# Decode softmax in four tiles, with its sums moved into the attention

**Profile.** One profiled execution on the slowest core, in us unless ns is written; L12 is line 12 of the kernel. 1 busy time (PEld: TensorE's weight loads), 2 busy tenths in 40 slices (PEclk: granted clock), 3 DMA queues, 4 the chain that ended last, 5 costly groups with the idle time before them and its releaser, 6 DMA issues. The chain is left out here.

```text
span 3806.8 us, 44892 instructions
## 1 busy us (share of the span) xinstructions
PE 3324.9 (87%) x14087; PEld 1795.8 (47%) x14087; DVE 2084.7 (55%) x3066; ACT 1047.5 (28%) x2520; POOL 120.7 (3%) x221
## 2 busy tenths in 40 slices
PE   2999999999269888999888499999999999667799
PEld 1444444444134333333333276767767767412343
DVE  1778887888447776887786043443444434313211
ACT  1111111110145554554463122223222322103111
POOL 0000000000010000000000000000000000000000
PEclk8999999999679999999999699999999999877899
DMA  5566666665155644645555500000000000425232
GB/s 212 173 194 195 193 201 197 195 203 178 67 158 182 195 134 152 184 143 178 160 164 169 195 12 11 22 11 11 22 11 11 22 11 12 22 77 155 95 110 73
DMA packets 243054, 448.06 MB, mean 118 GB/s; under 512 B 38529, under 2 KB 69249, under 8 KB 241850
## 3 DMA queue, kind: packets, MB, share of 16 engines
q1 hardware_dynamic: 222602, 412.12, 35.9%
q0 software_dynamic: 5696, 18.88, 1.4%
q10 hardware_dynamic: 14592, 15.24, 1.2%
HBM read 390.16 MB, written 55.99 MB: 117 GB/s over the span
## 5 line engine op out<-in xcount | busy, mean ns | idle before, releaser
L523 PE MATMUL ep_PJ<-ep_w,ep_xT 128*128 128x512 f32 x1792 | 781.9, 595 | 10.4 <-ACT ep_xT L383 10.4
L523 PEld LDWEIGHTS ep_PJ<-ep_w,ep_xT 128*128 128x128 f32 x1792 | 337.5, 190 | 420.3 <-issue 413.9
L1734 PE MATMUL mb_B<-ml_w,mp_xT 128*128 128x512 f32 x1024 | 446.4, 594 | 0.0
L444 DVE TENSOR_TENSOR ep_kpage<-ep_kpage,ep_q_bc 128x1024 f32<-128x1024 f32 x256 | 311.5, 1217 | 128.9 <-DMA ep_kpage<-in_cache_k_dram 128.6
L1007 ACT ACTIVATE at_vpage<-at_vpage,g_scores 128x64 f32<-128x64 f32 x1008 | 253.1, 338 | 262.3 <-DMA at_vpage<-in_cache_v_dram 262.3
L452 DVE TENSOR_REDUCE g_scores<-ep_kpage 128x1024 f32 (+1 forms) x256 | 311.6, 1217 | 11.5 <-DVE ep_kpage L444 3.3
L1103 DVE TENSOR_TENSOR at_acc<-at_acc,at_vpage 128x1024 f32<-128x1024 f32 x240 | 293.7, 1224 | 18.3 <-ACT at_vpage L1007 8.8
L1734 PEld LDWEIGHTS mb_B<-ml_w,mp_xT 128*128 128x128 f32 x1024 | 192.0, 190 | 230.1 <-issue 229.6
L1050 DVE TENSOR_REDUCE at_mpart<-at_S 128x2 f32<-128x1024 f32 (+3 forms) x160 | 170.3, 1065 | 220.2 <-PE at_S L1172 132.1
L1747 PE MATMUL mb_B<-mp_xT,ml_w 128*128 128x128 f32 x2048 | 252.3, 289 | 0.0
L1747 PEld LDWEIGHTS mb_B<-mp_xT,ml_w 128*128 128x128 f32 x2048 | 249.8, 205 | 0.0
(11 more groups left out here) (447 smaller groups left out, 3613.6 us busy)
## 6 DMA issues: line engine op xcount, KB each, us to landing
ep_kpage<-in_cache_k_dram SPq DMA_DIRECT2D x512, 256.0 KB, 3.0
at_vpage<-in_cache_v_dram SPq DMA_DIRECT2D x512, 256.0 KB, 3.0
ep_w<-in_even_w_in_dram SPq DMA_DIRECT2D x8, 1796.0 KB, 30.7
ml_w<-in_odd_w_in_dram SPq DMA_DIRECT2D x24, 512.0 KB
ep_x<-in_x_prompt_dram SPq DMA_DIRECT2D x16, 512.0 KB
scratch_mix<-ep_mixed SPq DMA_DIRECT2D x16, 512.0 KB, 3.0
at_stage<-scratch_mix SPq DMA_DIRECT2D x32, 256.0 KB, 3.5
at_xh<-in_x_prompt_dram POOLq DMA_DIRECT2D x32, 256.0 KB, 3.5
```

Of the source, the lines that this page charges most:

```text
L444: nc.vector.tensor_tensor(kpage[i][:], kpage[i][:], q_bc[r][:].unsqueeze(1).to_broadcast([P, 2, AW]), ALU.mult).then_inc(pr[i], 1)
L523: op = nc.tensor.matmul(BANK[name][:], xT[r][:, k, :], w[:, k, COL[name]:COL[name] + 512], start=k == 0, stop=k == KC - 1)
L1734: op = nc.tensor.matmul(B[banks[m]][:], xT[:, k, :], w[:, k, col + 512 * m:col + 512 * m + 512], start=k == 0, stop=k == KC - 1)
```

**Old kernel.**

| | us |
|---|---|
| time, median of 3 runs (lowest to highest) | 3809.93 (3805.85 to 3813.58) |
| the profiled execution's own time | 3808.97 |
| its span in the trace | 3806.8 |
| PE busy in the span | 3324.9 (87%) |
| DVE busy | 2084.7 (55%) |
| ACT busy | 1047.5 (28%) |

**Computes.**

```python
def fox_block(q, k, v, cq, ck, qpos, kpos):
    s = jnp.einsum('bqhd,bkhd->bhqk', q, k).astype(F32) * (q.shape[-1] ** -0.5)
    s = s + cq.swapaxes(1, 2)[:, :, :, None] - ck.swapaxes(1, 2)[:, :, None, :]
    s = jnp.where(kpos[None, :] <= qpos[:, None], s, -jnp.inf)
    p = jax.nn.softmax(s, axis=-1)
    return jnp.einsum('bhqk,bkhd->bqhd', p.astype(v.dtype), v)

def fox_sample(q, k, v, logf, kc, vc, lfc, page_table):
    DB, T, H, Dh = q.shape
    past = page_table.shape[1] * kc.shape[1]
    k_all = jnp.concatenate([kc[page_table].reshape(DB, past, H, Dh).astype(k.dtype), k], 1)
    v_all = jnp.concatenate([vc[page_table].reshape(DB, past, H, Dh).astype(v.dtype), v], 1)
    lf_all = jnp.concatenate([lfc[page_table].reshape(DB, past, H).astype(F32), logf], 1)
    c = jnp.cumsum(lf_all, axis=1)
    return fox_block(q, k_all, v_all, c[:, past:], c, past + jnp.arange(T), jnp.arange(past + T))
```

**Modification.** The page numbers for the gather are loaded in the first stage. In `decode_softmax` the four tiles are passed on one by one through gather, transpose, copy, scan, suffix matmuls, bias and maximum, each with semaphores of its own; the load of the output weight is issued after the gathers have landed. The scan of a tile is followed by the subtraction from its last column, which is written over the gathered rows. The own score no longer enters `scores` (whose rows shrink from 65 to 64 words): it is spread to all partitions by a matmul for the maximum, and exponentiated on its 8 partitions. The weights stay unnormalised; their sums are taken by a reduction at the start of `attend`, and the decoded rows are divided at its end.

```diff
                 sp.dma_start(pages[:], ...).then_inc(loads["pages"], 16)
-                sp.wait_ge(loads["pages"], 16)
+                    sp.dma_start(keep["idx"][:], io["page_table"].rearrange("b g -> (b g)").rearrange("(i p) -> p i", p=P)).then_inc(loads["pages"], 16)
+                sp.wait_ge(loads["pages"], 32)
...
 def decode_softmax(nc, io, keep):
...
         @block.sync
-                sp.dma_start(idx[:], io["page_table"]...).then_inc(loads["idx"], 16)
+            for i in range(4):
+                sp.wait_ge(rows_in[i], 16)
             for k in range(KC):
                 sp.dma_start(keep["w_out"][:, k, :], io["even_w_out"][k * P:(k + 1) * P, :]).then_inc(keep["w_out_in"], 16)
...
-            sp.dma_start(io["self_row"], keep["s_self"][:]).then_inc(stored, 16)
-            sp.wait_ge(stored, 16)
-                sp.dma_start(scores[0:1, :, :, PAGES], io["self_row"].rearrange("(o b) h -> o b h", o=1)).then_inc(back, 16)
-
-            sp.wait_ge(step.sem, len(step.names))
-                sp.dma_start(io["self_row"].rearrange("(o b) h -> o b h", o=1), scores[0:1, :, :, PAGES]).then_inc(stored, 16)
-            sp.wait_ge(stored, 32)
-            sp.dma_start(keep["s_self"][:], io["self_row"]).then_inc(back, 16)
-            sp.wait_ge(back, 32)
             sp.wait_ge(outs, 32)
...
         @block.scalar
+            def copy_out(i):
+                act.wait_ge(turned, i + 1)
                 for h in range(2):
                     dst = lf[:, 2 * i:2 * i + 2, 256 * h:256 * h + 256].rearrange("p b (h g) -> p h b g", h=4)
                     op = nc.scalar.activation(dst, B[2 * i + h][:].rearrange("p (h b g) -> p h b g", h=4, b=2), ACT.Copy)
+                op.then_inc(copied, 1)
...
-            nc.scalar.activation(flat, flat, ACT.Exp).then_inc(step.sem, 1)
+            for i in range(4):
+                act.wait_ge(lowered, i + 1)
+                nc.scalar.activation(flat(i), flat(i), ACT.Exp).then_inc(exped, 1)
+            act.wait_ge(best_step, 3)
+            nc.scalar.activation(keep["s_self"][:], keep["s_self"][:], ACT.Exp).then_inc(exped, 1)
...
         @block.vector
+            def scan(i):
+                dve.wait_ge(copied, i + 1)
+                nc.vector.tensor_tensor_scan(pair(later, i)..., run[:], pair(lf, i)..., 0.0, ALU.mult, ALU.add).then_inc(scanned, 1)
+                dve.wait_ge(scanned, i + 1)
+                l3 = heads(pair(later, i).rearrange("p b n -> p (b n)"))
+                nc.vector.tensor_tensor(heads(rows[:, i, :]), l3[:, :, PAGES - 1:PAGES].to_broadcast([P, 2 * AH, PAGES]), l3, ALU.subtract).then_inc(shifted, 1)
+
+            def bias(i):
+                for j in range(2):
+                    b = 2 * i + j
+                    dve.wait_ge(summed, b + 1)
+                    nc.vector.tensor_tensor(scores[:, b, :, :], scores[:, b, :, :], B[b][:].rearrange("p (h g) -> p h g", h=AH), ALU.add).then_inc(biased, 1)
+                dve.wait_ge(biased, 2 * i + 2)
+                nc.vector.tensor_reduce(top[:, 2 * AH * i:2 * AH * (i + 1)], flat(i), AX.X, ALU.max).then_inc(peaked, 1)
+
+            scan(0)
+            gate.wait(dve, "own")
+            nc.vector.tensor_copy(own[:], B[6][:, 0:NB * AH]).then_inc(gate.sem, 1)
+            scan(1)
+            bias(0)
+            scan(2)
+            bias(1)
+            scan(3)
+            bias(2)
+            bias(3)
...
-            nc.vector.tensor_reduce(mx[:], flat, AX.X, ALU.add).then_inc(step.sem, 1)
-            nc.vector.reciprocal(total[:], B[3][:, 0:NB * AH]).then_inc(step.sem, 1)
-            nc.vector.tensor_tensor(flat, flat, total[:].unsqueeze(2).to_broadcast([P, NB * AH, PAGES + 1]), ALU.mult).then_inc(step.sem, 1)
...
         @block.tensor
+            turn(0)
+            gate.wait(pe, "cum")
...
+            turn(1)
+            suffix(0)
+            turn(2)
+            suffix(1)
+            pe.wait_ge(gate.sem, len(gate.names))
+            turn(3)
+            suffix(2)
+            suffix(3)
...
 def attend(nc, io, keep):
...
                 nc.vector.tensor_copy(c_piece(2), cres[:]).then_inc(c_split, 1)
+            nc.vector.tensor_reduce(keep["w_sum"][:], keep["scores"][:].rearrange("p b h g -> p (b h) g"), AX.X, ALU.add).then_inc(w_summed, 1)
...
-            step = Chain(s2.sem("step"), "order turn self_v add_v gate turn_y yT project residual".split())
+            step = Chain(s2.sem("step"), "order turn pick total add_self inverse self_v add_v norm gate turn_y yT project residual".split())
...
+                nc.tensor.matmul(Z[0:NB, 0:NB * AH], keep["ones"][:, 0:NB], keep["w_sum"][:], start=True, stop=True)
...
+            keep["scores"] = Scope(nc, layer0, "g0").sb("scores", [P, NB, AH, PAGES])
```

More of the change, by code:

```diff
@@ L152, in _ @@
                 sp.dma_start(pages[:], io["page_table"].rearrange("(o b) p -> o (b p)", o=1)).then_inc(loads["pages"], 16)
-                sp.wait_ge(loads["pages"], 16)
+                with nc.allow_non_contiguous_dma(reason="512 page numbers"):
+                    sp.dma_start(keep["idx"][:], io["page_table"].rearrange("b g -> (b g)").rearrange("(i p) -> p i", p=P)).then_inc(loads["pages"], 16)
+                sp.wait_ge(loads["pages"], 32)
                 sp.wait_ge(step.sem, step.names.index("gates") + 1)
@@ L272, in _ @@
             def _(pe):
-                pe.wait_ge(const, 14)
+                pe.wait_ge(const, 13)
                 step.wait(pe, "turn_ws")
@@ L561, in decode_softmax @@
         pincl = s.sb("pincl", [P, AH * NT])
-        mx = s.sb("mx", [P, NB * AH])
-        mx1 = s.sb("mx1", [NB * AH, 1])
+        own = s.sb("own", [P, NB * AH])
+        top = s.sb("top", [P, NB * AH])
+        top1 = s.sb("top1", [NB * AH, 1])
         diag = s.sb("diag", [NB * AH, NB * AH])
-        total = s.sb("total", [P, NB * AH])
+        each = s.sb("each", [NB, NB, AH])
+        best = s.sb("best", [NB, AH])
         B = [s.ps(f"B{i}") for i in range(8)]
-        loads = s.sems("idx rows")
-        stored = s.sem("self_out")
-        back = s.sem("self_in")
+        rows_in = [s.sem(f"rows{i}") for i in range(4)]
         outs = s.sem("outs")
         run_ready = s.sem("run_ready")
-        step = Chain(s.sem("step"), "abs exp ln logf self turn lf "
-                     "scan later prompt_h prompt_scan prompt_excl suffix bias cum negc max turn_max max1 diag spread "
-                     "minus exps sums spread_sums inverse norm".split())
+        gate = Chain(s.sem("gate"), "abs exp ln logf self each prompt_h prompt_scan prompt_excl cum negc own".split())
+        turned, copied = s.sem("turned"), s.sem("copied")
+        scanned, shifted = s.sem("scanned"), s.sem("shifted")
+        summed, biased, peaked = s.sem("summed"), s.sem("biased"), s.sem("peaked")
+        peak = Chain(s.sem("peak"), "top turn_top top1 diag spread".split())
+        lowered, best_step, exped = s.sem("lowered"), s.sem("best_step"), s.sem("exped")
         scores = keep["scores"]
-        flat = scores[:].rearrange("p b h g -> p (b h) g")
+        pair = lambda ap, i: ap[:, 2 * i:2 * i + 2]
+        flat = lambda i: pair(scores, i).rearrange("p b h g -> p (b h) g")
+        heads = lambda ap: ap.rearrange("p (n g) -> p n g", g=PAGES)
         block = st.enter_context(nc.Block())
@@ L580, in _ @@
         def _(sp):
-            with nc.allow_non_contiguous_dma(reason="512 page numbers"):
-                sp.dma_start(idx[:], io["page_table"].rearrange("b g -> (b g)").rearrange("(i p) -> p i", p=P)).then_inc(loads["idx"], 16)
+            for i in range(4):
+                sp.wait_ge(rows_in[i], 16)
             for k in range(KC):
                 sp.dma_start(keep["w_out"][:, k, :], io["even_w_out"][k * P:(k + 1) * P, :]).then_inc(keep["w_out_in"], 16)
-            sp.wait_ge(step.sem, step.names.index("logf") + 1)
+            sp.wait_ge(gate.sem, gate.names.index("logf") + 1)
             with nc.allow_non_contiguous_dma(reason="gates are eight wide"):
@@ L605, in _ @@
         def _(pool):
-            pool.wait_ge(loads["idx"], 16)
             for i in range(4):
                 pool.indirect_dma_start(out=rows[:, i, :], out_offset=None, in_=io["cache_logf"],
-                                        in_offset=bass.IndirectOffsetOnAxis(ap=idx[:, i:i + 1], axis=0)).then_inc(loads["rows"], 16)
+                                        in_offset=bass.IndirectOffsetOnAxis(ap=keep["idx"][:, i:i + 1], axis=0)).then_inc(rows_in[i], 16)
             nc.gpsimd.memset(run[:], 1.0).then_inc(run_ready, 1)
-            pool.wait_ge(run_ready, 1)
-            nc.gpsimd.memset(run[:].rearrange("p (n g) -> p n g", g=PAGES)[:, :, 0:1], 0.0).then_inc(run_ready, 1)
             nc.gpsimd.memset(run_t[:], 1.0).then_inc(run_ready, 1)
-            pool.wait_ge(run_ready, 3)
+            pool.wait_ge(run_ready, 2)
+            nc.gpsimd.memset(heads(run[:])[:, :, 0:1], 0.0).then_inc(run_ready, 1)
```

(118 more changed lines are left out.)

26 lines of the change are left out of this document (5 added, 21 removed).

**After the run.** The edit saved 1.3% of the run time.

| | before | after |
|---|---|---|
| time, median of 4 runs each on one chip, us | 3810.39 | 3757.76 (3756.89 to 3769.57) |
| ratio to before (95% interval) | | 0.987 (0.9852 to 0.9889) |
| the profiled execution: own time, us | 3808.97 | 3769.57 |
| its span, us | 3806.8 | 3767.6 |

The kernel is 52.6 us faster by the medians (their quotient alone is 0.986, inside the interval of the ratio). The profiled execution of after is the slowest of its four; the other three took 3756.89, 3757.43 and 3758.10 us.

The account below looks back on a forecast made before the run. The prediction took the decode stage, one chain between two barriers, to bound the gain, its pipelined tiles bound by TensorE. Sum: 3809.9 - 20 - 3 - 26 + 2 = about 3763 us, range 3752 to 3776.

Parts of the forecast that it names:

- What the stage loses, the kernel loses: Decode stage, 954.0 to 1058.3 us: every engine stands between two barriers, so the kernel loses whatever length this stage loses.
- Taking the sums, the normalisation, and the store and read of 64 numbers off the stage's end: End of decode stage: sum 4.49, product and reciprocal 1.4, normalisation 4.49, memory trips with barrier removed; about 20 us saved.
- the exponential in pieces: End of decode stage: exponential (3.67 us) in four pieces, only the last, about 1, stays visible; 3 us saved.
- a barrier of some 2 us: End of decode stage: a barrier of this length stays, so the removed end work saves about 20 us.
- The tiles bound by TensorE, last maximum 26 us earlier: Decode stage: first tile near 960, then four tiles bound by TensorE; last maximum near 1000 instead of 1026.0, 26 us less.
- the higher of its two prices: Decode stage, 16 TensorE matmuls: 0.86 us each when its clock is high, near 1.9 when low.
- Gathers start 2 us earlier: Start of decode stage: the gathers start about 2 us earlier, helping the first tile land near 960 instead of 974.
- Gathers without the 4 MB weight beside them land earlier: Decode stage: gathers no longer share DMA engines with the 4 MB output weight; first tile near 960 instead of 974.
- Reduction in the attention free, last stage about 1 longer: Attention: added reduction of about 4.4 us fits VectorE's idle 15.83, so free; last stage: normalisation, about 1 us in all.
- The rival, that the kernel ends slower because rows of 64 words instead of 65 are slower to access: 457 VectorE instructions accessing scores, each 0.15 us longer: 69 more, 3832 us; chance of slower 0.03.
- the 49 forecast for it: Decode stage's forecast saving: 20 from its end, 3 from the exponential, 26 from the earlier last maximum.

**Why the prediction was right, and where a step of it missed.**

Forecast were 3763 us, within 3752 to 3776; the median came to 3757.76. The main cause of the gain is the decode stage, which sits alone between two barriers and fell from 104.16 to 47.36 us. Of these 56.8 us, 22.3 come from handing the four tiles on one by one, 23.3 from the work and from the store and read through memory that were taken off the stage's end, and the rest mostly from gathers that land earlier.

- **What the stage loses, the kernel loses: right.** The stage lost 56.8 us and the median 52.6. A kernel like the one after, with idle time added at the end of the stage, 65.2 us of it, took 64.0 us longer than the kernel after on the same chip (to within some 7 us), with the attention unchanged (1043.4 against 1043.0 us). Of the 4 us that did not reach the median, 1.07 are the later end of the first stage and 0.6 to 2.2 the longer last steps of the decoded rows; the interval does not allow a finer account.
- **Taking the sums, the normalisation, and the store and read of 64 numbers off the stage's end is worth 20, the exponential in pieces 3: right in sum.** From the last maximum to the next stage it took 32.28 us before and 9.03 after, 23.25 less. With the sums and the normalisation put back alone the stage grew by 10.2 us, with the store and the read put back alone by 11.0; a subtraction of trace times gives 2.6 for the exponential (3.7 us behind the subtraction before, 1.1 after). The end of the stage, forecast as a barrier of some 2 us, took 1.1 from the last exponential.
- **The tiles bound by TensorE, last maximum 26 us earlier: the step that missed.** It came 33.5 us earlier, counted from the stage's start. The start of the first transposes was well placed (6.46 us into the stage; forecast were about 6). What was mis-sized is the stretch from there to the last maximum: forecast 40 us, measured 31.87, before 51.79. It was priced as TensorE's work alone, and 40 us is near what the transposes and all sixteen products at the higher of its two prices would take (about 37). TensorE was busy for 25.82 us: five of the sixteen products took 1.66 to 2.04 us, in stretches with a granted clock of 0.52, the other eleven 1.02 to 1.29. VectorE, whose work the step left out, was busy for 24.83, and from the first scan on for 24.11 of 28.74 us against TensorE's 23.09: two engines nearly level, neither of which binds alone. With all four tiles handed over together the stretch took 49.28 us again and the stage 69.68: handing them on one by one is worth 22.3 us of the 56.8, the largest single part shown.
- **Gathers start 2 us earlier: missed.** The first was issued at 956.85 us against 956.55; the stage itself began 1.07 later, which leaves 0.8 us. GpSimd spent 1.6 us from the stage's start to its first gather and the profile names nothing that it waited for.
- **Gathers without the 4 MB weight beside them land earlier: right, but what that is worth depends on the rest.** With the weight loaded first again the first transposes came 4.0 us later and the stage was 3.35 longer. That was also the rival to overlap as the main cause, and by that number it is not. Where everything waits for the last gather it is worth more: with the tiles handed over together, but the gathers early, the first transposes came 11.38 us into the stage, against 20.09 before, 8.7 earlier. How much of the 8.7 is the weight and how much the page numbers, which are loaded earlier, no run separates.
- **Reduction in the attention free, last stage about 1 longer: right.** The 4.41 us reduction ended at 1011.00 and VectorE still waited 10.97 us for the first scores. From the first step of the decoded rows to their residual it took 21.6 us before, and 23.8 and 22.2 in two profiles after. The sum adds 2 us for this new work, of which its text accounts for about 1; measured are 0.6 to 2.2.
- **The rival, that the kernel ends slower because rows of 64 words instead of 65 are slower to access: did not happen.** The products with page weights took 1218 ns before and 1217 after, the sums that write the scores 1217 and 1216.

That the total lies only some 5 us from the forecast is in part chance: the stage saved 7.8 us more than the 49 forecast for it, and some 4 us of that did not reach the median.

Put back one by one, the four parts (handing on of tiles, place of the weight, store and read, sums) add up to 46.9 of the 56.8 us; they overlap, and need not add up. The kernel with the tiles handed over together gives the whole: its stage is 34.5 us shorter than before, 8.7 of it ahead of the first transposes, 2.5 between them and the last maximum (51.79 to 49.28) and 23.3 behind; handing the tiles on one by one saves the other 22.3. The 2.5 fit the prompt's gate sums that stood in the decode chain before (1.05 us at 997.82, and some 1.6 before the maximum at 1021.54); neither these nor the exponential was tried alone.

In the trace of before, 2.05 us passed from the issue of the first store, of eight rows, to the issue of the read that waited for it; the store of 64 scattered words took 7.45 to the next issue (7.55 in the run that put it back). The Trainium skill ("DMA: Bandwidth & Descriptors", section "Anatomy of one DMA — SWDGE (gpsimd) path") puts the fixed cost of a DMA at about 2 us, on GpSimd's path; the store and the read here are issued by SyncE. By that figure the two would be worth, as an estimate, about 4 us; measured were 11.0, and the measurement decides.

**What to carry to other kernels.**

A stage between two barriers in which no engine is busy for 40% of the time, and each waits for another's whole array, is a place where cutting the array into a few tiles pays: here 49.28 us of one stretch became 31.87 with the same work. Price such a pipeline by the busiest engine over the stretch plus the first tile's way to it or the last tile's way from it, and look at every engine before naming the one that binds. Here this gives 27.2 us by VectorE (3.13 to its first scan, then 24.11 busy) and 27.8 by TensorE (25.82 busy, then 1.98 to the last maximum) against 31.87 measured; the other 4 to 5 us are waits between the engines, so in this one case it is a lower bound. A small store and read through memory at the end of such a stage cost their whole latency (11.0 us for 64 numbers), and a reduction can be free where the trace shows a wait longer than it (4.41 us, with 10.97 still left).

**What the runs showed of the hardware.**

One execution of the same program took 12 us longer than three others, and its profile has an attention 10 to 14 us longer than six other profiles with the same code, with TensorE busy for 927.78 us where the second profile of the same kernel has 916.96 for the same 4688 matmuls. The granted clock was 0.94 there and 0.95 in the second profile, but another of the six has 0.94 too, with 1043.5 us, so the cause stays open. A single profile can so be off by more than a whole part of the change is worth; the length of the decode stage, a chain of waits, repeated to 0.04 us (47.36 and 47.40).

A scan over 128 x 1024 elements took 2.29 us, a subtraction of the same size 1.22, so the scan took 1.9 times as long. This agrees with the Trainium skill ("DVE: opcode table, instruction layouts, handler registers and perf-mode slots", section "6. Datapath and trigger behaviour"), which has the built-in scan run at half throughput.
